# Fourier branch: fold tokens s and 512 - s before the transform, 256 rows for cosines and 256 for sines

**Profile.** How to read it: one execution, slowest core, us unless ns; L and a number is a source line. 1 busy time by engine, 2 the same in 40 slices (tenths; PEclk the granted TensorE clock), 3 DMA queues, 4 the chain that set the end, 5 groups by cost and what they waited for, 6 DMA issues and landing times.

```text
span 1874.6 us, 24461 instructions
## 1 busy us (share of the span) xinstructions
PE 1808.3 (96%) x8642; PEld 1422.8 (76%) x8642; DVE 1193.6 (64%) x1720; ACT 377.9 (20%) x800; POOL 1226.2 (65%) x1189
## 2 busy tenths in 40 slices
PE   6999999999999999999999999999999899999997
PEld 3788888887875688878888888778545787888785
DVE  7888658873674311578833886799894987107613
ACT  2111000001314611121100001444776110001001
POOL 3476777675665366757777768947563858668771
PEclk8999999999999999999999999999999999999998
DMA  8555565542222023345525542513000213233221
GB/s 307 180 179 171 166 202 167 166 154 69 95 71 68 1 68 108 120 138 187 181 85 173 179 154 93 119 47 115 24 23 1 90 57 102 90 95 105 92 90 45
DMA packets 225033, 214.39 MB, mean 114 GB/s; under 512 B 22401, under 2 KB 220222, under 8 KB 224958
## 3 DMA queue, kind: packets, MB, share of 16 engines
q1 hardware_dynamic: 223904, 212.75, 35.4%
q10 hardware_dynamic: 1054, 0.66, 0.1%
HBM read 211.30 MB, written 2.10 MB: 114 GB/s over the span
## 4 chain that ended last, share of the span: by engine, by line
PE 68%; POOL 12%; issue 8%; DVE 8%; DMA 2%; ACT 1%; ACTq 0%; POOLq 0%; SPq 0%; DVEq 0%
PE ps L726 19%; PE ps L728 18%; PE ps L727 18%; POOL w_lo L660 8%; POOL w_hi L655 2%; DVE ada_sum L1782 2%; POOL w_hi L654 2%; PE ps L1238 1%; PE ps L1249 1%; PE ps L1040 1%; PE ps L1269 1%; DMA raw<-in_ffn_w_gate 1%; PE ps L1061 1%; PE ps L1049 1%; PE ps L808 1%
## 5 line engine op out<-in xcount | busy, mean ns | idle before, releaser
L660 POOL TENSOR_TENSOR w_lo<-raw,w_hi 128x512 fp32r<-128x512 f32 (+2 forms) x588 | 775.3, 1348 | 12.1
L726 PE MATMUL ps<-h_hi,w_hi 128*128 128x512 f32 (+1 forms) x1248 | 490.4, 393 | 1.6 <-DVE h_lo L2267 1.4
L728 PE MATMUL ps<-h_hi,w_lo 128*128 128x512 f32 (+1 forms) x1248 | 487.0, 390 | 0.0
L727 PE MATMUL ps<-h_lo,w_hi 128*128 128x512 f32 (+1 forms) x1248 | 486.6, 390 | 0.0
L652 POOL TENSOR_TENSOR w_hi<-raw,ones 128x8 fp32r<-128x8 f32 x147 | 34.5, 235 | 504.9 <-PE ps L728 396.1
L1782 DVE SCALAR_TENSOR_TENSOR ada_sum<-ada,cT,ada_sum 128x256 f32<-128x256 f32 x378 | 325.9, 862 | 13.4
L726 PEld LDWEIGHTS ps<-h_hi,w_hi 128*128 128x128 f32 (+1 forms) x1248 | 234.7, 188 | 54.7 <-issue 4.6
L728 PEld LDWEIGHTS ps<-h_hi,w_lo 128*128 128x128 f32 (+1 forms) x1248 | 234.6, 188 | 50.1
L727 PEld LDWEIGHTS ps<-h_lo,w_hi 128*128 128x128 f32 (+1 forms) x1248 | 234.9, 188 | 48.3
L726 PE MATMUL ps<-g_hi,w_hi 128*128 128x512 f32 x608 | 237.9, 391 | 3.3 <-ACT sg L1700 3.1
L728 PE MATMUL ps<-g_hi,w_lo 128*128 128x512 f32 x608 | 236.7, 389 | 0.0
(11 more groups left out here) (363 smaller groups left out, 2404.8 us busy)
## 6 DMA issues: line engine op xcount, KB each, us to landing
ada<-in_ada_w SPq DMA_DIRECT2D x31, 1024.0 KB, 5.2
ada<-in_w_ada SPq DMA_DIRECT2D x24, 1024.0 KB, 6.7
raw<-in_ffn_w_gate SPq DMA_DIRECT2D x22, 1024.0 KB, 6.8
raw<-in_ffn_w_up SPq DMA_DIRECT2D x22, 1024.0 KB, 5.1
raw<-in_w_in SPq DMA_DIRECT2D x16, 1024.0 KB, 5.1
raw<-in_w_up SPq DMA_DIRECT2D x16, 1024.0 KB, 5.3
raw<-in_w_down SPq DMA_DIRECT2D x16, 1024.0 KB, 5.0
raw<-in_ffn_w_down SPq DMA_DIRECT2D x16, 768.0 KB, 4.3
```

Source lines behind the costliest of these rows:

```text
L660: last = pool.tensor_tensor(lo[:, c], src[:, c], hi[:, c].bitcast(F32), ALU.subtract)
L726: pe.matmul(o, wh, xh, start=start, stop=False)
L727: pe.matmul(o, wh, xl, start=False, stop=False)
L728: return pe.matmul(o, wl, xh, start=False, stop=stop)
```

**Starting point.**

| what | value |
|---|---|
| median of 3 runs | 1876.72 us (1876.64 to 1876.93) |
| the profiled execution's own time | 1876.35 us |
| its span | 1874.6 us |
| TensorE busy | 1808.3 us (96%), granted clock 0.979 on average |
| GpSimd busy | 1226.2 us (65%) |
| VectorE busy | 1193.6 us (64%) |
| ScalarE busy | 377.9 us (20%) |
| DMA | 214.39 MB, mean 114 GB/s |

**Reference program.**

```python
def fourier_mix(u):                      # u: 1 x 512 tokens x 512
    ug = u.reshape(b, s, 4, 128)         # 4 groups of 128 channels
    f = jnp.fft.fft2(ug, axes=(1, 3), norm="ortho").real
    return f.reshape(b, s, 512)
```

**Patch.** The tokens 1 to 255 and 511 to 257 of u are added (columns 1 to 255 of the folded tile) and subtracted (columns 257 to 511); columns 0 and 256 are kept as they are. The cosine half (columns 0 to 255) goes along the channels through the cosines, the sine half through the sines, each with 128 columns instead of 256; token 256 goes through the cosines in a matmul of its own, into row 0 of the sine half's part. One table of 512 rows (256 of cosines, 256 of sines with row 256 replaced by alternating signs) then stands for the two of 512 rows. ScalarE copies the mirrored half of u out of PSUM, VectorE folds, ScalarE makes the high part of the folded tile and VectorE its low part. TensorE's order is: groups 0, 1, 2 along the channels, group 0 along the tokens, group 3 along the channels, groups 1, 2, 3 along the tokens. There is one weight tile fewer, so all later tiles change slots.

```diff
-    s = 2 * np.pi * (np.outer(np.arange(T), np.arange(T)) % T) / T
+    s = 2 * np.pi * (np.outer(np.arange(HT), np.arange(T)) % T) / T
     norm = (T * P) ** -0.5
-    dft_s = np.stack([np.cos(s) * norm, -np.sin(s) * norm]).astype(np.float32)
+    dft_s = np.concatenate([np.cos(s) * norm, -np.sin(s) * norm]).astype(np.float32)
+    dft_s[HT] = np.where(np.arange(T) % 2, -norm, norm)
...
 # TensorE
-        for gr in range(4):
-            for sp2 in range(2):
...
-                for c in range(2):
-                    s = slice(P * (2 * sp2 + c), P * (2 * sp2 + c) + P)
-                    last = mm3(ps[:, g % 4, 256 * c:256 * c + 256], u_hi[:, gr, s], u_lo[:, gr, s], ch, cl, True, True)
...
-        for j in range(2):
-            pe.wait_ge(split_done, W_DFT_S + j + 1)
-            th, tl = slot(w_hi, W_DFT_S + j, 4, T), slot(w_lo, W_DFT_S + j, 4, T)
-            for gr in range(4):
...
-                for c in range(NQ):
-                    lo = (a_lo_0, a_lo_1)[c // 2][:, c % 2, gr, P * j:P * j + P]
-                    last = mm3(ps[:, (g + gr) % 4], a_hi[:, c, gr, P * j:P * j + P], lo, th[:, c], tl[:, c],
-                               j == 0 and c == 0, j == 1 and c == NQ - 1)
...
+        def along_d(gr):
+            pe.wait_ge(win_free, g + gr - 3)
+            pe.wait_ge(u_low, gr + 1)
+            b = (g + gr) % 4
+            for k in range(4):
+                c = slice(P * k, P * k + P)
+                d = slice(P * (k // 2), P * (k // 2) + P)
+                last = mm3(ps[:, b, c], u_hi[:, gr, c], u_lo[:, gr, c], ch[:, d], cl[:, d], True, True)
+                if k == 2:
+                    last = mm3(ps[0:1, b, c], u_hi[:, gr, HT:HT + 1], u_lo[:, gr, HT:HT + 1], ch[:, 0:P], cl[:, 0:P], True, True)
+            signal(last, win_mm, gr, 4)
+
+        def along_s(gr):
+            if gr == 0:
+                pe.wait_ge(split_done, W_DFT_S + 1)
+            pe.wait_ge(win_free, g + gr + 1)
+            for k in range(4):
+                c = slice(P * k, P * k + P)
+                last = mm3(ps[:, (g + 4 + gr) % 4], a_hi[:, gr, c], a_lo[:, gr, c], th[:, k], tl[:, k], k == 0, k == 3)
+            signal(last, win_mm, gr, 4)
+
+        th, tl = slot(w_hi, W_DFT_S, 4, T), slot(w_lo, W_DFT_S, 4, T)
+        for gr in range(3):
+            along_d(gr)
+        along_s(0)
+        along_d(3)
+        for gr in range(1, 4):
+            along_s(gr)
...
 # ScalarE
-            act.copy(u_hi[:, j], ps[:, (6 + j) % 4]).then_inc(win_hi, 1)
-        for j in range(8):
...
+            act.copy(upper_u[:, j % 2], ps[:, (6 + j) % 4, HT:T]).then_inc(u_half, 1)
+            act.wait_ge(u_folded, 2 * j + 2)
+            act.wait_ge(win_free, 7 + j)
+            act.copy(u_hi[:, j], tt[:, j % 2]).then_inc(win_hi, 1)
+        for j in range(4):
+            wait_product(act, win_mm, j, 4, W_DFT_D, before=5)
+            act.copy(a_hi[:, j], ps[:, (10 + j) % 4]).then_inc(win_hi, 1)
...
 # VectorE
+        for j in range(5):
+            if j < 4:
+                f, u = tt[:, j % 2], ps[:, (6 + j) % 4]
+                dve.wait_ge(u_half, j + 1)
+                if j >= 2:
+                    dve.wait_ge(u_low, j - 1)
+                first, mirrored = u[:, 1:HT], upper_u[:, j % 2, HT - 1:0:-1]
+                dve.tensor_tensor(f[:, 1:HT], first, mirrored, ALU.add).then_inc(u_folded, 1)
+                dve.tensor_tensor(f[:, HT + 1:T], first, mirrored, ALU.subtract).then_inc(u_folded, 1)
+                dve.tensor_copy(f[:, 0:T:HT], u[:, 0:T:HT]).then_inc(win_free, 1)
+            if j:
+                k = j - 1
+                dve.wait_ge(win_hi, k + 1)
+                dve.tensor_tensor(u_lo[:, k], tt[:, k % 2], u_hi[:, k].bitcast(F32), ALU.subtract).then_inc(u_low, 1)
         for j in range(4):
-            dve.wait_ge(win_hi, j + 1)
-            dve.tensor_tensor(u_lo[:, j], ps[:, (6 + j) % 4], u_hi[:, j].bitcast(F32), ALU.subtract).then_inc(win_free, 1)
-        for j in range(8):
...
             dve.wait_ge(win_hi, 4 + j + 1)
...
+            dve.tensor_tensor(a_lo[:, j], ps[:, (10 + j) % 4], a_hi[:, j].bitcast(F32), ALU.subtract).then_inc(win_free, 1)
```

More of the change, by code:

```diff
@@ L28 @@
 NQ = T // P
+HT = T // 2
 D_FF = 2816
@@ L66 @@
 W_DFT_S = W_DFT_D + 1
-W_FO = W_DFT_S + 2
+W_FO = W_DFT_S + 1
 W_QUP = W_FO + 2
@@ L200, in build @@
     u_lo = place("u_lo", [P, 4, T], F32R, at=at(54))
-    a_hi = place("a_hi", [P, NQ, 4, 256], F32R, at=at(62))
-    a_lo_0 = place("a_lo_0", [P, 2, 4, 256], F32R, at=at(78))
-    a_lo_1 = place("a_lo_1", [P, 2, 4, 256], F32R, at=at(0))
+    a_hi = place("a_hi", [P, 4, T], F32R, at=at(62))
+    a_lo = place("a_lo", [P, 4, T], F32R, at=at(78))
+    upper_u = place("upper_u", [P, 2, HT], at=at(0))
     k_all = place("k_all", [QK, MLA_HEADS, T], at=at(46))
@@ L299, in build @@
     win_mm, win_hi, win_free = sem("win_mm"), sem("win_hi"), sem("win_free")
+    u_half, u_folded, u_low = sem("u_half"), sem("u_folded"), sem("u_low")
     ang, sin_done = sem("ang"), sem("sin_done")
@@ L358, in tile_plan @@
             t[W_MIX + j] = whole(w_in[:, :, c0:c0 + n])
+        t[W_DFT_S] = whole(a["dft_s"].rearrange("(k p) m -> p k m", p=P))
         t[W_DFT_D] = whole(a["dft_d"].rearrange("(k p) m -> p k m", p=P))
         for j in range(2):
-            t[W_DFT_S + j] = whole(a["dft_s"][j].rearrange("(k p) m -> p k m", p=P))
             t[W_FO + j] = whole(w2d(a["w_fourier_out"])[:, :, 512 * j:512 * j + 512])
@@ L954, in _ @@
         ch, cl = slot(w_hi, n, 1, 256)[:, 0], slot(w_lo, n, 1, 256)[:, 0]
-        for gr in range(4):
-            for sp2 in range(2):
-                pe.wait_ge(win_free, g - 3)
-                if sp2 == 0:
-                    pe.wait_ge(win_free, 7 + gr)
-                for c in range(2):
-                    s = slice(P * (2 * sp2 + c), P * (2 * sp2 + c) + P)
-                    last = mm3(ps[:, g % 4, 256 * c:256 * c + 256], u_hi[:, gr, s], u_lo[:, gr, s], ch, cl, True, True)
-                signal(last, win_mm, g - 10, 8)
-                g += 1
@@ L965, in _ @@
-        for j in range(2):
-            pe.wait_ge(split_done, W_DFT_S + j + 1)
-            th, tl = slot(w_hi, W_DFT_S + j, 4, T), slot(w_lo, W_DFT_S + j, 4, T)
-            for gr in range(4):
-                if j == 0:
-                    pe.wait_ge(win_free, 15 + gr)
-                for c in range(NQ):
-                    lo = (a_lo_0, a_lo_1)[c // 2][:, c % 2, gr, P * j:P * j + P]
-                    last = mm3(ps[:, (g + gr) % 4], a_hi[:, c, gr, P * j:P * j + P], lo, th[:, c], tl[:, c],
-                               j == 0 and c == 0, j == 1 and c == NQ - 1)
[L975 to L978, removed]
@@ L979, in _ @@
-        g += 4
+        def along_d(gr):
[9 more added lines that the diff above has]
+            signal(last, win_mm, gr, 4)
@@ L980, in _ @@
+        along_s(0)
+        along_d(3)
+        for gr in range(1, 4):
+            along_s(gr)
+        g += 8
         for j in range(2):
@@ L987, in _ @@
                     if j == 0 and first == 0 and k >= 2:
-                        pe.wait_ge(win_free, 19 + k)
+                        pe.wait_ge(win_free, 15 + k)
                     for m in (first, first + 1):
@@ L994, in _ @@
                 g += 2
-        pe.wait_ge(win_free, 30)
+        pe.wait_ge(win_free, 26)
         pe.wait_ge(l_lo_done, 5)
@@ L1496, in _ @@
         for j in range(4):
-            g = 18 + j
-            wait_product(act, win_mm, j, 4, W_DFT_S, tiles=2, before=12)
+            g = 14 + j
+            wait_product(act, win_mm, j, 4, W_DFT_S, before=8)
             act.copy(u_hi[:, j], ps[:, g % 4]).then_inc(win_hi, 1)
@@ L1514, in _ @@
             if r == 0:
-                act.wait_ge(win_free, 30)
+                act.wait_ge(win_free, 26)
                 act.copy(rp_raw1[0:QK, 0], kr_raw[:]).then_inc(rp_raw, 1)
@@ L1930, in _ @@
                 dve.tensor_tensor(s[:], s[:], sq[:, j % 2], ALU.add).then_inc(l_acc, 1)
+        for j in range(5):
[12 more added lines that the diff above has]
+                dve.tensor_tensor(u_lo[:, k], tt[:, k % 2], u_hi[:, k].bitcast(F32), ALU.subtract).then_inc(u_low, 1)
         for j in range(4):
-            dve.wait_ge(win_hi, j + 1)
-            dve.tensor_tensor(u_lo[:, j], ps[:, (6 + j) % 4], u_hi[:, j].bitcast(F32), ALU.subtract).then_inc(win_free, 1)
-        for j in range(8):
-            g = 10 + j
             dve.wait_ge(win_hi, 4 + j + 1)
-            sp2, gr = j % 2, j // 2
-            dve.tensor_tensor((a_lo_0, a_lo_1)[sp2][:, :, gr, :], ps[:, g % 4].rearrange("p (c m) -> p c m", c=2),
-                              a_hi[:, 2 * sp2:2 * sp2 + 2, gr, :].bitcast(F32), ALU.subtract).then_inc(win_free, 1)
+            dve.tensor_tensor(a_lo[:, j], ps[:, (10 + j) % 4], a_hi[:, j].bitcast(F32), ALU.subtract).then_inc(win_free, 1)
         for i, dst in enumerate((std, rb)):
@@ L1955, in _ @@
         for j in range(4):
-            dve.wait_ge(win_hi, 12 + j + 1)
```

(7 more changed lines are left out.)

**Predicted.** The prediction took VectorE's kept order, with the reciprocals waiting for the fourth a_lo, to delay the output product. Its terms, 3.0 + 0.7 + 1.7 = 5.4 us of loss, gave 1882.1 us, range 1877.5 to 1885.5.

**Outcome.** The edit hardly moved the run time (+0.45%).

| | before | after |
|---|---|---|
| median | 1876.91 us (6 runs, 1876.64 to 1878.93) | 1886.74 us (6 runs, 1882.94 to 1888.23) |
| profiled execution: its own time, its span | 1876.35 us, 1874.6 us | 1887.88 us, 1885.3 us |
| TensorE busy | 1808.3 us | 1802.4 us |
| mean granted clock | 0.979 | 0.973 |

The changed kernel is slower: ratio 1.0045, 95% interval 1.0034 to 1.0056. The ratio compares runs of both kernels made beside each other; single runs of one kernel differ by several microseconds, so the ratio is the number to go by. TensorE is busy for 6 us less and the kernel ends about 8 to 10 us later.

A forecast was written before the change was run, and what follows sets the result against it.

The forecast's parts named there:

- TensorE's saving of 10.8 us would end in idle time: Transform along the tokens: 48 of 96 matmuls go, 10.8 us; with VectorE's order kept, TensorE idles 11 us from 511.
- The price of narrow matmuls: Along the channels: 60 matmuls instead of 48, at 0.116 us per 128-column matmul.
- The reciprocals 4.9 us late: On VectorE, waiting for the fourth a_lo: reciprocals start at about 503.9 us instead of 499.0.
- 497.8 + 2.8 + 1.7 + 1.4: Reciprocals' start: table's split end, group 0 along the tokens, fourth group along the channels, then cast and low part.
- The scaling 0.7 us longer under the next split: On VectorE: the next split covers all of the latents' scaling, not its second half, costing another 0.7 us.
- Unhindered scaling alone: Strongest way to no loss: scaling takes 7.2 us instead of 10.7, clock holds, product starts at 519.0; 1876.3 us.
- The product 3.7 us late: Fourier output product, waiting for u_lo: starts 3 us late, plus 0.7 us from the longer scaling.
- The clock after the idle stretch: At the output product: about 3.4 us at 1.2 GHz instead of 2.4 after TensorE's idling, costing 1.7 us.
- the delay would stay to the end: Behind the product: rotation on VectorE and then matmuls start from its end, so the 5.4 us delay stays.

**Why the direction was right and the size too small.**

The main cause of the slower kernel is the order in which VectorE gets its work. The change moved the fourth group's step along the channels behind the first step along the tokens on TensorE, and VectorE, which works in program order, had two reciprocals (6.6 us) and the scaling of the latents queued behind that group's low part, and the low parts that the output product needs behind those. VectorE idled 7.38 us at that point, and TensorE, done with its shorter transform at 513.65 us, waited 13.30 us for VectorE. Shown by putting back TensorE's order alone: 1874.74 us against 1886.74, ratio to the kernel before 0.9993 (0.9982 to 1.0005), with the fold and all narrow matmuls still in. Three things hang on that order and came back together: the reciprocals' start (6.6 us), the scaling's overlap with a split on GpSimd (2.9 us), and the pause of TensorE around 498 us, 0.51 us instead of 2.00, behind which the clock then held. With TensorE's order kept and only the square roots and reciprocals taken ahead of the fourth group, the product came 5.0 us sooner and the time was 1881.27 us, ratio 1.0026 (1.0016 to 1.0035).

The account of the profiled executions: the output product starts 6.4 us later, counted from the start of the table's split; 9 of its matmuls run at half clock, 3.98 us (526.95 to 530.93) instead of 2.05, which is 1.9 us; and 1.5 us are lost to the clock in the rotation. Together 9.8 us. Of the 6.4 us, 1.7 came from half clock too, so about half of the loss in the traces, 5.1 us, was lost at half clock behind gaps of TensorE, and the rest is the later reciprocals and the slower scaling. The kernel with TensorE's order put back still loses to the clock at the product and in the rotation; there the product's start, 3.0 us sooner than before the change, pays for it. The spans differ by 10.7 us, of which 0.8 us lay already ahead of the stage.

Step by step:

- That TensorE's saving of 10.8 us would end in idle time since VectorE's order was kept: right. TensorE had nothing to do from 513.65 to 526.95 us. The forecast had it idle from 511 us; its own terms (497.8 + 10.8 + 1.7) give 510.3.
- The price of narrow matmuls, 0.116 us each taken from another 128-column product: right; they start every 0.11 us, those with one stationary column every 0.06 us, and a group of 15 takes 1.5 us.
- The reciprocals 4.9 us late: too small, the first term that was mis-sized. They came 6.8 us late against the start of the table's split. (The forecast's own terms, 497.8 + 2.8 + 1.7 + 1.4, give 503.7 us and not 503.9, so 4.7 us late.) It took group 0 along the tokens as 2.8 us at full clock; behind a pause of 2.00 us it took 4.44 us at a clock of 0.50 for most of it, 1.7 us more than at full clock. And the split, taken as ending when it did before, lasted 0.65 us longer. Part of that goes with the fold, of which the forecast says nothing here: its low parts have two SBUF inputs instead of one in PSUM, the last two took 2.16 us together where the ones ahead took 0.68 us each, and the GpSimd operation beside them took 1.48 us instead of 1.05.
- The scaling 0.7 us longer under the next split: the mechanism was right, the size was 1.7 us (12.3 instead of 10.6), the second term that was mis-sized. How strong it is, the kernel with that split moved behind the scaling shows: 7.0 us instead of 12.3 for the ten operations, and 1880.61 us, ratio 1.0019 (1.0009 to 1.0028). Unhindered scaling alone was so not enough for no loss: the product still started 30.4 us behind the table's split against 29.3 before the change, and the clock was at 0.50 when it did. When only the reciprocals were moved ahead, the scaling fell under two splits and took 14.0 us, so that 1881.27 us was reached and not the time of the kernel with TensorE's order put back.
- The product 3.7 us late: measured 6.4 us, for which the two terms above account within 0.2 us. Of their 8.5 us, 2.3 us are swallowed, as before the change the first two low parts (done at 517.5 us) had waited that long for TensorE (519.8 us).
- The clock after the idle stretch costs 1.7 us at the product: right, 1.9 us. What was missed is that the clock would fall at two more places, 1.7 us around 501 us (in the reciprocals' term) and 1.5 us in the rotation. With TensorE's gaps filled by matmuls that nobody reads the clock stayed at 1.00 around 501 us and at the product, the product began 1.4 us sooner and the first score 3.3 us sooner; the time was 1883.28 us, ratio 1.0039 (1.0025 to 1.0052), not clearly apart from the changed kernel's 1.0045. By the Trainium skill ("TensorE: Matmul & The Clock Gate", section "HAM oscillation — how this bites in real kernels") waits between batches of matmuls set TensorE back to its lower clock and the next batch begins cold; the trace agrees, 0.50 from 525 to 531 us behind 13 us of waiting.
- That the delay would stay to the end: right, 10.7 us at the first score, and 10.9 us at two reciprocals far behind it (1211.7 and 1866.2 us after, 1200.8 and 1855.3 us before).

So 5.4 us were forecast as the likeliest loss, 1882.1 us, with an upper end of 1885.5. The path through VectorE's queue was right; what was missing is 1.0 us of scaling, the longer split and two of the three falls of the clock, for which the forecast had no term. The medians differ by 9.8 us, and the median of 1886.74 lies above that end; the ratio gives 8.4 us on 1876.7, or 1885.2, just below it.

**What to carry to other kernels.**

When TensorE's part of a stage is shortened, follow each in-order queue of the other engines from the moved result to the next thing TensorE needs, and ask what independent work stands in between; here taking u_lo and the reciprocals forward (1873.86 us) turned a loss of 0.45% into a gain of 0.13% (0.02% to 0.24%). Shortening one engine also moves the others' work against each other: the same ten VectorE operations took between 7.0 and 14.0 us, by what GpSimd did beside them. And a shorter busy time that only opens gaps in TensorE can be charged again as half clock behind them, here 1.9 us behind the wait of 13.30 us.

**What the runs showed of the hardware.**

- VectorE operations with two SBUF inputs take 0.69 to 0.75 us for 128x512 when GpSimd rests and 1.4 to 1.8 us while it splits weights; the reciprocal takes 3.34 us either way, and a low part with one input in PSUM 0.69 us either way. GpSimd is slowed as well: four quarters of a split took 5.03 us beside the reciprocals and 6.58 us beside the scaling. By the Trainium skill ("SBUF — State Buffer", section "Who interferes with whom") a VectorE instruction with two SBUF inputs contends with a GpSimd instruction that reads SBUF, and one that has at most one and uses a single port doesn't; the trace agrees in all these rows. In the kernel with the split moved behind the scaling a tensor_scalar with one full-size SBUF input also took 1.38 us beside a split, against 0.43 and 0.49 us for such operations with GpSimd at rest.
- After a pause of 2.00 us that followed 45 narrow matmuls the clock fell to 0.50 at about 500.5 us, when TensorE was busy again, and came back about 3 us later; with a pause of 0.51 us at that place, in the kernel with TensorE's order put back, it stayed at 1.00. Behind the pause of 1.70 us in the rotation, the same in all kernels, it fell to 0.50 in the changed kernel, in the one with TensorE's order put back, in the one with its gaps filled and in the one with the later split, but it stayed at 1.00 in the kernel before and in the two with the reciprocals first (in one of them u_lo was taken forward too). What decides that is open.
